# Two experts on 128 slots: pairs of experts i and i + 8, one of four 32-slot quarters given to either, in a decoder trunk with grouped mixture of experts

### What is the reference?

```python
gbest = argmax(sum of the top 2 scores of each group of 4 experts)
_, idx = lax.top_k(jnp.where(in_group, sel, -jnp.inf), 2)
gates = probs[idx] / sum(probs[idx])
h = silu(einsum('td,edf->tef', xt, w_gate)) * einsum('td,edf->tef', xt, w_up)
y = einsum('tef,efd->td', h * comb[:, :, None], w_down)   # w: 16 experts, 1024x512, 1024x512, 512x1024, f32
x = layer_norm(alpha * x + y)
```

### What was edited?

A pair is now experts i and i + 8. The 128 slots of a pair are four quarters of 32, and every product becomes four products of 32 stationary columns: quarter 1 belongs to expert i, quarters 2 and 3 to expert i + 8, and quarter 0 to expert i, or to expert i + 8 where that one has more than 64 tokens and expert i at most 32 (not in pair 0). `second` holds that choice; TensorE reads it into a register, and the weights of quarter 0 are addressed by it. An expert with the third quarter so has 96 slots, and its count for the extra rounds is 32 less. The second part of the gather stands ahead of the turning of the gates, with other banks, and steps 3 and 4 of the load queue take the chunks of DOWN ahead of those of UP. Some buffers are placed elsewhere, and the idle products that fill waits have other widths.

```diff
-                w = w[layer, bass.ds(2 * index + e, 1), part * rows:(part + 1) * rows, :]
+                w = w[layer, bass.ds(index + PAIRS * e, 1), part * rows:(part + 1) * rows, :]
...
                     if p < 3:
-                        order = FIRST + REST
+                        order = NEXT_GATES + NEXT_UPS + LAST_UP + DOWNS
                     elif p < 5:
-                        order = REST[0:1] + FIRST + REST[1:]
+                        order = LAST_UP + NEXT_GATES + DOWNS + NEXT_UPS
+                    elif p < PAIRS - 1:
+                        order = LAST_UP + DOWNS + NEXT_GATES + NEXT_UPS
...
+                step(V.tensor_scalar(second_f[:, 1:PAIRS], ps[:, BANK_B, N + PAIRS + 1:N + E], float(SLOTS), None, ALU.is_gt))
+                step(V.scalar_tensor_tensor(second_f[:, 1:PAIRS], ps[:, BANK_B, N + 1:N + PAIRS], SHARE + 0.5,
+                                            second_f[:, 1:PAIRS], ALU.is_lt, ALU.mult))
+                V.tensor_copy(second[0:1, 1:PAIRS], second_f[0:1, 1:PAIRS])
+                V.tensor_copy(count_f[0:1, 0, 0:PAIRS], ps[0:1, BANK_B, N:N + PAIRS])
+                step(V.scalar_tensor_tensor(count_f[0:1, 0, PAIRS:E], second_f[0:1, 0:PAIRS], -float(SHARE),
+                                            ps[0:1, BANK_B, N + PAIRS:N + E], ALU.mult, ALU.add))
...
+                def weight_of(who, odd, matrix, part, k):
+                    home, first, other = chunk_places(layer, odd, chunk_of(matrix, part, 0))
+                    return home[:, bass.ds(who * (other - first) + first + k * COLS, COLS)]
...
+                rows_of = [slice(q * SHARE, (q + 1) * SHARE) for q in range(4)]
+
-                def into_hidden(bank, two, odd, matrix, ends):
+                def into_hidden(bank, two, odd, matrix, ends, who):
...
                         for k in range(HALF_K):
-                            for e in range(2):
-                                half = slice(e * SLOTS, (e + 1) * SLOTS)
-                                own = slice((2 - 2 * odd + e) * SLOTS, (3 - 2 * odd + e) * SLOTS)
-                                last = mm(ps[half, bank, :], xe[:, HALF_K * part + k, own], weight(odd, matrix, part, e)[:, k, :],
+                            for rows, w in zip(rows_of, (weight_of(who, odd, matrix, part, k),
+                                                         weight(odd, matrix, part, 0)[:, k, :],
+                                                         weight(odd, matrix, part, 1)[:, k, :],
+                                                         weight(odd, matrix, part, 1)[:, k, :])):
+                                last = mm(ps[rows, bank, :], own[:, HALF_K * part + k, rows], w,
                                           start=part == 0 and k == 0, stop=part == 1 and k == HALF_K - 1)
...
+                    who = pe.value_load(second[0:1, bass.ds(i, 1)], min_val=0, max_val=1)
+                    pe.wait_ge(put_done, c0 + i + 1)
+                    into_hidden(BANK_A, two, odd, GATE, gate_ps, who)
...
                     if not odd:
                         pe.wait_ge(pick_ready, picked(layer, two, 1))
                         pe.wait_ge(xr_ready, 2 * layer + 2)
-                        gather(range(0, 4), (BANK_C, BANK_D))
+                        gather(range(0, 4), (BANK_C, BANK_D)).then_inc(xe_ps, 1)
...
+                    if not odd:
+                        gather(range(4, 6), (BANK_B,))
+                        pe.wait_ge(xe_dve, gathered(layer, two, 0) + 1)
+                        gather(range(6, 8), (BANK_D,)).then_inc(xe_ps, 1)
+                        pe.wait_ge(ht_ready, pair + 1)
```

More of the change, by code:

```diff
@@ L31 @@
 COLS = 512
+CHUNK_SIZE = KT // 2 * COLS
+SHARE = 32
 ALPHA = (2.0 * LAYERS) ** 0.25
@@ L91, in sem, with low_part @@
             return ctx.enter_context(nc.semaphore(name))
[L94 to L97, removed]
+        with nc.sbuf_tensor("ring_lo0", [P, RING // 2, HALF_K, COLS], F32R) as ring_lo0, \
+                nc.sbuf_tensor("ring_lo1", [P, RING // 2, HALF_K, COLS], F32R) as ring_lo1, \
+                nc.sbuf_tensor("w_hi", [P, HI, HALF_K, COLS], F32R) as w_hi, \
                 nc.sbuf_tensor("x_hi", [P, KT, T], F32R) as x_hi:
             pass
-        spare = sb("spare", [P, SPARE, HALF_K, COLS])
+        weights = sb("weights", [P, RING + SPARE + 1, HALF_K, COLS])
+        ring = weights[:, 0:RING, :, :]
+        spare = weights[:, RING:RING + SPARE, :, :]
+        last_place = weights[:, RING + SPARE, :, :]
+        def low_part(i):
+            half, slot_ = divmod(piece_slot(i), RING // 2)
+            return (ring_lo0, ring_lo1)[half][:, slot_, :, :]
+        K = 256
+        with nc.sbuf_tensor("rounded", [P, 54 * K], F32R) as rounded:
+            pass
+        scratch = sb("scratch", [P, 54 * K])
         x = sb("x_sb", [P, TT, D])
@@ L138, in build @@
         ss = sb("ss", [P, 2 * HEADS])
[L141 to L144, removed]
         def at(place, *shape, parts=P, home=scratch):
             size = math.prod(shape)
-            assert place + size <= 62 * K
+            assert 0 <= place and place + size <= 54 * K
             ap = home[0:parts, place:place + size]
@@ L153, in at @@
             return ap.rearrange(f"p ({' '.join(names)}) -> p {' '.join(names)}", **dict(zip(names, shape)))
[L155 to L160, removed]
+        v = last_place.rearrange("p k n -> p (k n)").rearrange("p (t n) -> p t n", t=TT)
+        hb, hd, hk, hf = (at(8 * K * i, 4, 2 * T) for i in range(4))
+        e2 = at(32 * K, 2, 2 * T)
+        scm = at(36 * K, 2, 2 * T)
+        o3 = at(40 * K, 3, D)
         o = o3[:, 0:TT, :]
@@ L163, in build @@
         kbT, state = third[:, 0], third[:, 1]
-        junk = at(60 * K, 2 * T)
+        junk = at(52 * K, 2 * T)
         elast = sb("elast", [P, 4, 2, 2])
         iota_i = e2[:, 0, 0:T].bitcast(I32)
[L167 to L175, removed]
+        ln2_gb = at(0, 2, D)
+        g = at(8 * K, TT, D)
+        y_hi = at(16 * K, KT, T, home=rounded)
+        y_lo = at(24 * K, KT, T, home=rounded)
+        kT = at(16 * K, KT, T)
+        qT = at(24 * K, KT, T)
+        s_ex = at(32 * K, 2, 2, 3 * P)
         TURNED = 6
-        aT = [at(16 * K + 3 * P * i, 3, P) for i in range(TURNED - 1)] + [at(46 * K, 3, P)]
+        aT = [at(8 * K + 3 * P * i, 3, P) for i in range(TURNED - 1)] + [at(38 * K, 3, P)]
         amx = sb("amx", [P, 2, 4])
@@ L181, in build @@
         floor = sb("floor", [P, TT, HEADS])
-        rt = sb("rt", [P, 9, TT * E])
+        rt = sb("rt", [P, 8, TT * E])
         fold = sb("fold", [P, E])
-        rg = sb("rg", [P, 12, TT * E])
+        rg = sb("rg", [P, 11, TT * E])
         round_e, round_c = (rg[0:1, first:first + 2, :].rearrange("p a n -> p (a n)")[:, 0:PAIRS * ROUNDS].bitcast(I32)
@@ L190, in build @@
         versus = sb("versus", [P, TT * GROUPS, 4, 4])
-        slot = sb("slot", [P, TT, E + 2])
-        gate = sb("gate", [P, TT, E + 2])
+        slot = sb("slot", [P, TT, E])
+        gate = sb("gate", [P, TT, E])
+        slot_of = sb("slot_of", [P, TT, 4 * (PAIRS + 1)])
+        gate_of = sb("gate_of", [P, TT, 4 * PAIRS])
+        second_f = rg[:, 6, 0:PAIRS]
+        second = sb("second", [1, PAIRS], I32)
         count_f = sb("count_f", [1, 4, E])
@@ L196, in build @@
         chunks = sb("chunks", [1, PAIRS], I32)
-        xn = at(0, TT, D)
-        late = [at(first, HALF_K, COLS) for first in (8 * K, 54 * K, 0)]
+        xn = v
+        LATE = (0, 46 * K)
+        late = [at(first, HALF_K, COLS) for first in LATE] + [last_place]
         xr_lo = x_lo[:, :, :].rearrange("p k t -> p (k t)").rearrange("p (t n) -> p t n", t=TT)
-        place = [16 * K]
+        place = [8 * K]
         def carve(*shape, parts=P, home=scratch):
@@ L209, in carve @@
             return ap
-        pick = carve(TT, 4, SLOTS, home=rounded)
-        pick_g = carve(TT, 2, SLOTS)
+        pick = carve(TT, 8, SHARE, home=rounded)
+        pick_g = carve(TT, 4, SHARE)
         xe = carve(KT, 4 * SLOTS)
@@ L241, in build @@
         xr_hi = carve(TT, D, home=rounded)
[L242 removed]
+        assert place[0] == 46 * K
         ps = ctx.enter_context(nc.psum_tensor("ps", [P, 8, COLS], F32))
@@ L301, in build @@
         x_half = [sem(f"x_half{t}") for t in range(TT)]
+        gates_ready = sem("gates_ready")
         xn_step = sem("xn_step")
@@ L431, in chunk_place, with chunk_places @@
             return ring[:, chunk_slot(layer, c), :, :]
+        def chunk_places(layer, odd, c):
+            if odd and c == SPARE:
+                return scratch, *LATE
+            first, other = ((RING + min(i, SPARE) if odd and i < TWICE else chunk_slot(layer, i)) * CHUNK_SIZE
+                            for i in (c, c + 1))
+            return weights[:, :, :, :].rearrange("p s k n -> p (s k n)"), first, other
         def multiplied(i):
@@ L450, in picked, with of_pair @@
             return (PAIRS // 2 + 1) * layer + two + (2 if odd else 1)
+        def of_pair(ap, i):
```

(144 more changed lines are left out.)

8 lines of the change are left out of this document (4 added, 4 removed).

### What does the profiler show before the change?

How to read it: one execution, slowest core, us unless ns; L and a number is a source line. 1 busy time by engine, 2 the same in 40 slices (tenths; PEclk the granted TensorE clock), 3 DMA queues, 4 the chain that set the end, 5 groups by cost and what they waited for, 6 DMA issues and landing times.

```text
span 764.4 us, 10586 instructions
## 1 busy us (share of the span) xinstructions
PE 738.0 (97%) x4068; PEld 437.0 (57%) x4069; DVE 292.2 (38%) x521; ACT 240.9 (32%) x455; POOL 109.5 (14%) x68
## 2 busy tenths in 40 slices
PE   9999999999999899999999999999999899999994
PEld 6989887644353353353799878644353353335332
DVE  5689927642111110120667656742111111112114
ACT  5556356332111111120735666332111111112112
POOL 2133000067000000002140000067000000000013
PEclk9999999999999999999999999999999999999998
DMA  8998335959999999999995435959999999994311
GB/s 319 304 389 321 113 110 220 385 219 423 418 424 421 423 421 400 423 421 415 388 388 204 135 142 220 382 236 422 422 422 422 421 423 408 424 421 157 166 55 55
DMA packets 51446, 246.13 MB, mean 322 GB/s; under 512 B 6265, under 2 KB 6482, under 8 KB 26834
## 3 DMA queue, kind: packets, MB, share of 16 engines
q1 hardware_dynamic: 51410, 245.65, 80.9%
HBM read 244.58 MB, written 1.05 MB: 321 GB/s over the span
## 4 chain that ended last, share of the span: by engine, by line
PE 74%; DMA 15%; DVE 6%; ACT 2%; issue 2%; POOL 0%; SPq 0%; POOLq 0%; ACTq 0%; DVEq 0%
PE ps L1936 20%; DMA ring<-in_moe_w_down 12%; PE ps L1948 12%; PE ps L1737 11%; PE ps L1732 10%; PE ps L1922 3%; DMA ring<-in_moe_w_up 3%; PE ps L1903 3%; PE ps L1693 2%; DVE ring_lo L1117 2%; PE ps L1987 2%; PE ps L1665 1%; PE ps L1911 1%; PE ps L2019 1%; PE ps L1773 1%
## 5 line engine op out<-in xcount | busy, mean ns | idle before, releaser
L1936 PE MATMUL ps<-ring,scratch 128*64 128x512 f32 x576 | 140.4, 593 | 0.4 <-DMA ring<-in_moe_w_up 0.4
L1948 PE MATMUL ps<-ring,scratch 128*64 128x512 f32 x512 | 114.3, 596 | 9.4 <-DMA ring<-in_moe_w_down 9.4
L1117 DVE TENSOR_TENSOR ring_lo<-ring,w_hi 128x2048 fp32r<-128x2048 f32 x36 | 83.4, 2332 | 18.4 <-ACT w_hi L741 18.1
L1936 PEld LDWEIGHTS ps<-ring,scratch 128*64 128x64 f32 x576 | 47.1, 137 | 71.1 <-issue 69.3
L698 POOL TENSOR_TENSOR scratch<-rounded,gate 128x256 f32<-128x256 f32 x16 | 14.1, 882 | 493.5 <-PE ps L2080 310.0
L1948 PEld LDWEIGHTS ps<-ring,scratch 128*64 128x64 f32 x512 | 36.6, 137 | 75.6 <-issue 73.1
L741 ACT ACTIVATE w_hi<-ring 128x2048 fp32r<-128x2048 f32 x35 | 66.7, 1914 | 28.6 <-PE ps L1737 15.7
L1533 DVE TENSOR_TENSOR scratch<-ps,scratch 128x512 f32<-128x512 f32 x16 | 11.1, 692 | 157.4 <-PE ps L1936 157.4
L1544 DVE SCALAR_TENSOR_TENSOR rounded<-ps,gslot,rounded 128x512 fp32r<-128x512 f32 x32 | 24.0, 751 | 107.1 <-ACT rounded L988 107.1
L1936 PE MATMUL ps<-spare,scratch 128*64 128x512 f32 x256 | 56.3, 592 | 0.0
L1936 PE MATMUL ps<-scratch 128*64 128x512 f32 x192 | 56.2, 592 | 0.0
(11 more groups left out here) (297 smaller groups left out, 1089.9 us busy)
## 6 DMA issues: line engine op xcount, KB each, us to landing
ring<-in_moe_w_down SPq DMA_DIRECT2D x64, 1024.0 KB, 13.3
ring<-in_moe_w_up SPq DMA_DIRECT2D x40, 1024.0 KB, 14.8
ring<-in_moe_w_gate SPq DMA_DIRECT2D x32, 1024.0 KB, 10.8
spare<-in_moe_w_gate SPq DMA_DIRECT2D x32, 1024.0 KB, 14.9
scratch<-in_moe_w_up SPq DMA_DIRECT2D x24, 1024.0 KB, 19.6
ring<-in_a_w_in SPq DMA_DIRECT2D x15, 1024.0 KB, 12.9
ring<-in_kv_w SPq DMA_DIRECT2D x8, 1024.0 KB, 15.1
ring<-in_a_w_out SPq DMA_DIRECT2D x4, 1024.0 KB, 14.6
```

What stands on the lines that cost most here:

```text
L1117: V.tensor_tensor(ring_lo[:, piece_slot(i), :, :], ring[:, piece_slot(i), :, :], w_hi[:, i % HI, :, :].bitcast(F32), ALU.subtract).then_in ...
L1936: last = mm(ps[half, bank, :], xe[:, HALF_K * part + k, own], weight(odd, matrix, part, e)[:, k, :], start=part == 0 and k == 0, stop=part ...
L1948: last = mm(ps[half, bank, :], hT[:, 2 * part + k, half], weight(odd, DOWN, part, e)[:, 2 * k + cols, :], start=part == 0 and k == 0, stop ...
```

### How long did it take before?

| | |
|---|---|
| time, median of 3 runs | 767.24 us (767.23 to 768.08) |
| the profiled execution: its own time | 766.43 us |
| its span in the trace | 764.4 us |
| granted TensorE clock, mean | 0.995 |
| PE busy | 738.0 us (97%) |
| DMA, mean | 322 GB/s over the span |

### Did it help?

The kernel now needs 5.4% less time.

The changed kernel takes 725.52 us (median of four runs, 724.21 to 726.14) against 767.24 us before. The ratio is 0.9458, with a 95% interval of 0.9445 to 0.9471: 41.7 us less. The profiled execution took 726.05 us, with a span of 724.3 us.

What follows compares the result with a forecast made beforehand. The prediction took the end of layer 1 to be bound by TensorE, with the weights already there. It summed 767.2 - 40.3 (overflow rounds) + 2 (register addressing) = 729 us, range 719 to 764.

Steps and rivals of the forecast that it cites:

- two overflow rounds: End of layer 1, last two pairs: rounds of 20.3 and 20.0 us on the chain, 40.3 us together, nearly all to be gained.
- both rounds would go: Layer 1, experts 12 to 15: new partners have at most 32 tokens, since others average well under 30; 40.3 us.
- the weights come soon enough: End of layer 1: the last DOWN load is asked for some 20 us earlier and lands by about 703 us.
- Four products side by side cost no more than two: Expert products: four of 32 columns run side by side at unchanged cost; only two at a time would mean some 1050 us.
- register addressing: Products of quarter 0: may cost 1 or 2 us; steps a sixth longer by register arithmetic would give 782 us.
- the first term: End of layer 1: the 40.3 us subtracted for the two overflow rounds.

### Why the prediction held, and which term was mis-sized

**The main cause** is that two overflow rounds no longer run. In the kernel before, experts 13 and 14 of layer 1 each had more than 64 tokens, and each cost a round of 20 us on the chain of waits, at the end of the layer where no weights were waited for. The kernel before with these rounds left out (and with them the further tokens of the two experts), and nothing else changed, took 725.93 us against 766.07: 40.4 us at the ratio of 0.9474. Taken the other way, the changed kernel with the shared quarter always left to the first expert of a pair took 763.93 us, with both rounds back at 20.3 us each; by these ratios (0.9965 and 0.9458) the sharing is worth 38.9 us. The forecast read 40.3 us from the chain. It held because a round stands on the chain whole, from the end of the pair's hidden products to what comes next, and because the weights came in time without it.

**That both rounds would go** needed two partners, experts 5 and 6, with at most 32 tokens each. The forecast did not read their counts; it argued from the average that two experts above 64 leave the others, which is at most about 27 (512 places less 130, over 14 experts). No line of the traces shows the counts, but both rounds are gone, and both come back where only the sharing is taken away, so the condition was met in both pairs. It also needed experts 13 and 14 to have at most 96 tokens, where the forecast knew only 65 to 128; the kernel before with rounds above 96 tokens alone had none. An average 5 below the limit promises nothing for two given experts: in this step the forecast had some luck.

**That the weights come soon enough** was forecast too: the last DOWN load would be asked for 20 us earlier and land by about 703 us, when TensorE wants it. It is issued at 682.78 us instead of 703.03, its four chunks land 17.5 us after their issue (median), and the last products start at 702.60 us without a wait on the chain.

**Four products side by side cost no more than two.** The forecast took this from a small group of products of the router with 32 columns, whose weight loads start about 20 ns apart, and it held for 512 moving columns: 64 instructions in 7.05 us against 32 in 7.04. The Trainium skill, in "TensorEngine Tiling (Array Packing)", Theoretical Speedup, gives a speedup of up to two for a dimension of 64 or less and of up to four for one of 32 or less. The trace agrees: twice the instructions in the same 7.05 us.

**The term that was mis-sized is register addressing.** The forecast gave it 1 or 2 us. With quarter 0 at a fixed address the ratio to the kernel before is 0.9401 (720.63 us) against 0.9458 for the changed kernel: 4.4 us, with intervals that leave it between about 3 and 6. It isn't the time of the arithmetic itself: the 384 register operations of some 46 ns each are hidden, as a pair's products into the hidden layer (GATE and UP) take 13.73 us with and without them. The time stands as waits in the first pass of the loop, 4.42 and 2.81 us in layer 1, at places that come right after a skipped overflow branch. At a fixed address they are 2.85 and 0.68 us, and with two products of 64 columns, a shorter program still, they are gone (one of 1.69 us is left in layer 0). So they come with the program's length, of which the register part is one piece; that it is the length is argued from these runs and not shown by one of its own.

**What the forecast left out** is that the other parts of the change gain time. With two products of 64 columns in the changed kernel it took 719.68 us, 0.82% (6.3 us) less than the kernel before without rounds. About 1.9 us of that come before the first expert product, which starts at 156.43 us instead of 158.35, in a stretch where the idle products have other widths. Behind it TensorE waits less: the kernel before without rounds, and the changed kernel with two products (what, us in total, times, longest):

```profile
PE ps L1948 <- DMA ring<-in_moe_w_down: 9.4, 8, 1.3
PE ps L1922 <- ACT scratch L975: 2.3, 2, 1.1
PE ps L1936 <- DMA ring<-in_moe_w_up: 1.1, 1, 1.1
```

```profile
PE ps L2027 <- DMA weights<-in_moe_w_up: 3.2, 4, 1.2
PE ps L2010 <- issue: 1.7, 1, 1.7
...
PE ps L2027 <- DMA scratch<-in_moe_w_up: 0.9, 1, 0.9
```

12.8 us of waits became 5.8. With the gather's second part in its new place the first gather no longer waits for ScalarE, and the waits for DOWN chunks are gone; waits for UP chunks took part of that back (4.1 us instead of 1.1). How much belongs to the load queue, to the gather, to the new pairs and buffers and to the narrower idle products was not tried.

In a row, the runs give 767.2 - 40.4 (rounds) - 6.3 (queue, gather, idle products and the rest) + 0.7 (four products, within the noise) + 4.4 (register addressing) = 725.6 us, against 725.5 measured. This sum closes by its making, as each term is the difference of two neighbouring ratios; what it shows is the size of each step. The forecast of 729 us had the first term right. Its 3.5 us too many come from the gain of 6.3 us that it left out, less what it gave too little to register addressing.

### What carries over to other kernels?

Extra work for a rare case is worth its full length on the chain when it falls into a stretch that one engine binds; look for its lines on the chain before counting its instructions, and check that the loads behind it can come sooner by as much. Unused width of the array can take a second purpose: four narrow products ran here in the time of two wider ones. The longer loop body was paid for in its first pass (waits of 4.42 and 2.81 us) and not in its rate (13.73 us a pair), so compare the first pass with a later one. And where the gain hangs on the data, read the counts and don't argue from their average.

### What did the runs show of the hardware that was not expected?

The waits of 4.42 and 2.81 us in the first pass of layer 1, in the changed kernel, have no engine behind them. In each of them the weight queue is full and one transfer starts on the instruction queue. The view of 512.0 to 516.4 us, kernel after, queue: packets, MB, share:

```profile
DMA packets 254, 1.85 MB, mean 421 GB/s; under 512 B 29, under 2 KB 29, under 8 KB 29
...
q1 hardware_dynamic: 253, 1.84, 99.5%
q8 instruction: 1, 0.02, 1.5%
```

Over the whole span the instruction queue moved 28 packets in 0.46 MB with four products and register addresses, 27 with a fixed address, 24 with two products and 23 in the kernel before. The Trainium skill's "Runtime: NRT & Kernel Launch", Instruction fetch mechanics, says that instructions come in blocks of 16 KiB by DMA and that a taken branch out of the blocks at hand has to wait for its target's block. The trace agrees on the size: 0.46 MB in 28 packets is 16.4 KB each. Its times fit the wait too. The packet records of the traces give the time at which the last block before each wait's end had landed:

| run and place | block landed, us | TensorE waits, us | end of wait after landing, us |
|---|---|---|---|
| changed kernel, layer 0, first pair | 169.31 | 170.52 to 171.30 | 1.99 |
| changed kernel, layer 1, first pair | 514.51 | 511.99 to 516.41 | 1.90 |
| changed kernel, layer 1, second pair | 544.41 | 543.38 to 546.19 | 1.78 |
| fixed address, layer 1, first pair | 512.69 | 511.68 to 514.53 | 1.84 |
| fixed address, layer 1, second pair | 541.61 | 542.70 to 543.38 | 1.77 |
| two products, layer 0, first pair | 170.97 | 170.70 to 172.38 | 1.41 |
| two products, layer 1, first pair | 508.79 | none (products end at 511.93) | |

In the six waits TensorE goes on 1.4 to 2.0 us after a block has landed, and where the block landed 3.1 us before the products' end there is no wait. The four such waits of the changed kernel with quarter 0 left to the first expert end 1.7 to 2.0 us after a block's landing too. That the block was waited for is thus borne out by its times; no run moved a block alone, and the view doesn't say which engine a block is for. The full weight queue is not seen to slow a block: those in the table took 0.9 to 1.1 us each, as did the blocks at 402 to 430 us, where the changed kernel's queues moved 122 to 227 GB/s. Why a block is asked for when it is stays open.

The wait also costs clock. Stretches of the kernel after: length, busy time of TensorE, its weight loads, VectorE, ScalarE and GpSimd, granted clock, DMA share, GB/s.

```profile
512.00:516.40 4.40, 0.00 (x0) 0.02 (x1) 0.69 (x1) 0.00 (x0) 4.32 (x2) 1.00 1.01 421
516.40:520.30 3.90, 3.89 (x21) 3.90 (x21) 0.36 (x1) 0.36 (x1) 3.81 (x2) 0.56 1.02 427
520.30:522.50 2.20, 2.20 (x20) 2.10 (x18) 0.67 (x3) 1.18 (x4) 2.20 (x1) 1.00 1.01 417
```

After 4.4 us without a product the granted clock is 0.56 for 3.9 us, so mostly at the lower of its two levels, 1.2 GHz; the 16 gather products there take 3.49 us, against 2.10 us in later pairs. So a wait of 4.4 us cost almost 6.
